# Two-stage generators for the RWKV blocks of a hybrid decoder layer, interleaved block by block, and the attention output kept in DRAM

## The chip, the cores and the metric

The kernel runs on all 8 cores of one Trainium2 chip. Each core has a tensor engine (PE, with its weight loads listed as PEld), a vector engine (DVE), a scalar engine (ACT), GpSimd (POOL), a sync engine (SP) that here only issues DMAs, an on-chip memory (SBUF), and eight PSUM banks of 128 x 512 float32, which the code calls `pb[0]` to `pb[7]`. Every engine works through its own queue in the order in which the program wrote it; semaphores tie the queues together. The cores do not talk to each other: core c computes prompt c and samples 4c to 4c+3. The metric is the device time of the slowest core, in microseconds (us).

## The reference

One decoder layer on a prompt of 2048 tokens (per core) and on 4 sample tokens. The normalised input is projected; one part of the columns goes through three groups of windowed attention, another through RWKV-7 time mixing; both results are projected, gated and merged, and a SwiGLU feed-forward network follows.

```python
def rwkv7_time_mix(p, prev, wkv0, lw):
    xm = pf + (shifted - pf) * lw['mu_shift']            # token shift
    r, k, v, xw, xa, xg = split_cols(xm, ...)
    log_w = -softplus(-(lw['w0'] + tanh(xw) @ lw['w2'])) - 0.5
    decay = exp(-exp(log_w))
    a = sigmoid(lw['a0'] + xa @ lw['a2'])
    gate = sigmoid(xg) @ lw['g2']
    ...
    def step(S, inp):
        sa = einsum('bhij,bhj->bhi', S, -kk_t)
        S = S * w_t + sa * (kk_t * a_t) + v_t * k_t      # outer products
        return S, einsum('bhij,bhj->bhi', S, r_t)
    ...                                                  # group norm of y, bonus, times gate

def hybrid_mixer(...):
    ...
    y_a = o_a @ lw['w_proj_a']                           # o_a: the attention output
    y_b = o_b @ lw['w_proj_b']                           # o_b: the time-mixing output
    merged = sigmoid(gate_a) * y_a + sigmoid(gate_b) * y_b
    out = merged @ lw['w_out']
```

The outputs are the layer's result for prompt and samples, the new keys and values, the last projected row (shift) and the last RWKV state.

## The kernel before, in words

The program is one long list of instructions that a small scheduler (`Sched`, line 50) appends to five queues in program order. `S.do`, `S.mm` and `S.dma` take the buffers (`Buf`) that an instruction reads and writes, and add waits for the instructions that wrote or read them last. Nothing is reordered: what is written first in Python stands first in its engine's queue, and a wait holds up all that stands behind it on that engine. All matmuls are recorded under line 150 and all transposes (and the last matmul of a list that is one) under line 149, since these are lines of the helper.

The stages, one after another, with a barrier on all engines and outstanding DMAs between them (`S.barrier`):

- **Normalisation.** The input is normalised and transposed into `hT` (kept to the end).
- **Attention**, 3 groups. Queries go into `QT` (128 x 4 x 2176, bf16), which lives to the end of the program; when all groups are done, `QT` is overwritten by the attention output (lines 618 and 628), read again as `w_proj_a`'s operand (line 1090), and later reused as space for 4 of the 22 feed-forward tiles (`act_tile`, line 1133).
- **RWKV**, `rwkv_pass(hh)`, line 645, once for each half of the 16 heads. The pass first loads its weights and constants, then runs `rwkv_block(c)` for c = 0 to 15 (128 tokens each) and for c = 16, the block of the 4 sample tokens (`isX`).
- **Merge** (lines 1062 to 1105), **output projection** (to 1126), **feed-forward** (to 1185), each with its own weight loads on the POOL queue.

A block `rwkv_block(c)` of the prompt, in program order:

1. Five column groups (line 778): 24 matmuls into bank 0 or 1 in turn (`bk = grp % 2`), then six DVE operations (lines 809 and 812) that form the token shift and write `rT`, `kT`, `vT`, `lw`, `xg`.
2. Tanh and sigmoids on ACT (831 to 833), sixteen small float32 matmuls (834, 836) into banks 2 and 3, eight sigmoids (839, 841), the gate matmuls (843) into bank 4 and the copy to `gate_sb` (845).
3. Running sums on DVE (852), two exponentials on ACT (855, 856).
4. Normalisation of k: DVE (860, 861), one float32 matmul pair into bank 5 (862), DVE (863), logarithm and exponential on ACT (865, 866), five DVE operations (867 to 871).
5. Transposes and operands of the chunk form: `Vtok` (876, 877), `rkT` (878, 879), `bon` (881, 882), `AR` (884, 886), `ARbd` (887, 888), `BT`, `KhT` (889, 890), and `Btok`, `Ktok` (891 to 894).
6. For each of 4 head pairs `a`: two matmuls of 512 columns into banks 0 and 1, masked by DVE into `XS1[a]`, `XS2[a]` (904, 905), a transpose and copy to `L0` (909), three matmuls and a copy to `Ut` (916).
7. The doubling loop, k = 0 to 6 and a = 0 to 3: three matmuls and an ACT copy to `Ut` (933, 128 x 128); for k < 6 also four matmuls into bank 5 or 6 and a DVE copy to `LN` (941, 128 x 512). One pass of this body is called a pair below, since it makes two copies.
8. Output into bank 7, state update `Mst` on DVE (956), `M0bd` on ACT (960, 961).
9. Group norm: lines 1013 to 1030, a chain on DVE with one square and one square root on ACT, then four transposes of `ob` (1032) and the copy into `o_bT` (1034).

The next block's group 0 follows directly in every queue. Steps 1 to 5 are called stage A below, steps 6 to 9 stage B. Only `Mst` and `M0bd` carry anything from one block to the next.

## Time and profile before

| | us |
|---|---|
| median of 2 runs | 5272.01 (5271.45 to 5272.56) |
| the profiled execution, own time | 5273.15 |
| its span on the slowest core (core 1) | 5271.6 |
| spans of the 8 cores | 5253.5 to 5271.6 |
| PE busy | 2869.7 |
| DVE busy | 2450.5 |
| ACT busy | 1388.5 |

The profile is of one execution on the slowest core. Busy time is the sum of an engine's instruction records; matmuls are pipelined, so that a busy PE need not be at its peak. The granted clock is a share of the tensor engine's full 2.4 GHz: 1.00 is 2.4 GHz and 0.50 is 1.2 GHz, and a figure in between is a mean over a stretch that had both. "Idle before" a record says how long the engine stood still before it and, behind the arrow, which engine and line released it.

### The profile page before, as it was taken

The numbers are of one execution on the slowest core, as the hardware profiler recorded it, in microseconds if no ns is written. First come the engines' busy times: TensorE is split into PE (matmuls) and PEld (weight loads), VectorE is DVE, ScalarE is ACT, GpSimd is POOL, SyncE is SP. The second block draws the span as 40 slices with busy tenths as digits, with TensorE's granted clock in tenths as the row PEclk, the third lists the DMA queues.
The fourth block names the chain that finished last, engine by engine and source line by source line (L and its number), as shares of the span: only waits on it lengthen the run. The fifth ranks groups of instructions, "written<-read, shape, count | busy, mean of one in ns | idle before, by whom it ended". The sixth has DMA issues, their size and how long they took to land.

```text
span 5271.6 us, 66454 instructions; the slowest of 8 cores (5253.5 to 5271.6 us)
## 1 busy us (share of the span) xinstructions
PE 2869.7 (54%) x20996; PEld 1700.3 (32%) x20996; DVE 2450.5 (46%) x4785; ACT 1388.5 (26%) x3256; POOL 73.3 (1%) x92
## 2 busy tenths in 40 slices
PE   1645736633555545555424555555545359569948
PEld 0312313311333333333313333333333224234423
DVE  3412424333666666666525666666666313222212
ACT  3332322210332333333202333333332012221101
POOL 0000000000000000000000000000000000001100
PEclk9955956655667767677656777767677579789979
DMA  2120201102000000000020000000000120333332
GB/s 75 26 36 15 42 8 46 41 9 39 1 1 1 1 1 1 1 1 1 3 46 1 1 1 1 1 1 1 1 1 2 20 45 1 96 72 37 37 77 103
DMA packets 130297, 117.74 MB, mean 22 GB/s; under 512 B 84227, under 2 KB 111636, under 8 KB 129958
## 3 DMA queue, kind: packets, MB, share of 16 engines
q0 software_dynamic: 76672, 44.05, 6.5%
q1 hardware_dynamic: 53286, 69.44, 4.2%
q8 instruction: 180, 2.95, 0.2%
q14 instruction: 159, 1.30, 0.1%
HBM read 127.76 MB, written 29.76 MB: 30 GB/s over the span
## 4 chain that ended last, share of the span: by engine, by line
DVE 35%; PE 34%; issue 12%; ACT 9%; DMA 7%; DVEq 1%; ACTq 0%; SPq 0%; POOL 0%; POOLq 0%
PE pb L150 31%; DVE t_LN L941 6%; PE pb L149 3%; DVE t_tmix L809 3%; ACT t_PT L536 2%; DVE t_XS L904 2%; DVEq L81 1%; DVE t_Mst L956 1%; DVE t_PM L542 1%; DMA t_E4xst<-x_scr 1%; DMA t_Wd<-w_down 1%; DVE t_S L852 1%; DVE t_t L446 1%; DVE t_vT L812 1%; DVE t_kT L812 1%
## 5 line engine op out<-in xcount | busy, mean ns | idle before, releaser
L941 DVE CAST t_LN<-pb 128x512 bf16<-128x512 f32 x768 | 503.7, 689 | 79.7 <-PE pb L150 54.3
L150 PE MATMUL pb<-t_hT,t_Ws 128*128 128x129 bf16 (+2 forms) x4080 | 326.6, 251 | 107.1 <-DVE t_kT L812 40.3
L150 PEld LDWEIGHTS pb<-t_hT,t_Ws 128*128 128x128 bf16 (+1 forms) x4080 | 304.7, 115 | 126.4 <-issue 122.7
L933 ACT CAST t_U<-pb 128x128 bf16<-128x128 f32 x896 | 237.5, 267 | 349.5 <-PE pb L150 347.6
L150 PE MATMUL pb<-t_LN 128*128 128x128 bf16 x2560 | 253.1, 222 | 117.7 <-DVE t_LN L941 88.7
L150 PE MATMUL pb<-t_W,t_hT 128*128 128x512 bf16 (+1 forms) x1224 | 299.9, 406 | 27.6 <-DMA t_W<-w_in 27.6
L150 PE MATMUL pb<-t_PM,t_Vt 128*64 128x128 bf16 x600 | 72.7, 304 | 340.9 <-DVE t_PM L542 340.9
L542 DVE TENSOR_TENSOR t_PM<-t_PT,t_amask 128x512 bf16<-128x512 bf16 (+1 forms) x192 | 69.9, 364 | 394.3 <-ACT t_PT L536 394.3
L149 PE MATMUL pb<-t_identb,t_ob 128*128 128x128 bf16 (+1 forms) x136 | 19.2, 292 | 415.7 <-DVE t_ob L1030 415.7
L809 DVE TENSOR_SCALAR t_tmix<-pb,t_mu_c 128x128 f32<-128x128 f32 (+1 forms) x480 | 168.1, 350 | 160.1 <-PE pb L150 108.8
L536 ACT ACTIVATE t_PT<-pb 128x256 bf16<-128x256 f32 (+1 forms) x384 | 129.6, 338 | 367.8 <-PE pb L150 350.1
L150 PE MATMUL pb<-t_U,t_identb 128*128 128x128 bf16 x896 | 210.5, 236 | 18.4 <-ACT t_U L933 12.3
L150 PEld LDWEIGHTS pb<-t_LN 128*128 128x128 bf16 x2560 | 157.3, 98 | 175.2 <-issue 173.4
L150 PEld LDWEIGHTS pb<-t_W,t_hT 128*128 128x128 bf16 (+1 forms) x1224 | 141.7, 118 | 163.2 <-issue 43.9
L150 PE MATMUL pb<-t_hT,t_WG 128*128 128x512 bf16 (+1 forms) x880 | 181.3, 348 | 8.4 <-DMA t_WG<-w_gate 8.4
L150 PE MATMUL pb<-t_hT,t_WU 128*128 128x512 bf16 (+1 forms) x880 | 179.9, 346 | 0.0
L831 ACT ACT_TABLE_LOAD x33 | 42.3, 1283 | 514.6 <-DVE t_lw L812 492.9
L150 PE MATMUL pb<-t_U,t_LN 128*128 128x64 bf16 x1536 | 174.2, 197 | 0.0
L904 DVE TENSOR_TENSOR t_XS<-pb,t_rmask 128x512 bf16<-128x512 f32 x128 | 88.5, 692 | 170.7 <-PE pb L150 170.7
L150 PE MATMUL pb<-t_hT,t_Wg 128*128 128x512 bf16 (+1 forms) x640 | 127.6, 353 | 71.2 <-DMA t_Wpb<-w_proj_b 71.2
L150 PE MATMUL pb<-t_lw,t_w2a 64*128 64x128 f32 x544 | 95.3, 403 | 120.8 <-ACT t_lw L831 118.4
L150 PEld LDWEIGHTS pb<-t_PM,t_Vt 128*64 128x64 bf16 x600 | 36.8, 135 | 379.3 <-issue 379.3
(278 smaller groups left out, 5597.6 us busy)
## 6 DMA issues: line engine op xcount, KB each, us to landing
kv_p<-t_kv SPq DMA_DIRECT2D x21, 512.0 KB, 2.7
t_W<-w_in POOLq DMA_DIRECT2D x9, 1024.0 KB, 18.6
x_scr<-t_E2xst SPq DMA_DIRECT2D x17, 512.0 KB
t_E4xst<-x_scr SPq DMA_DIRECT2D x17, 512.0 KB
t_Axst<-x SPq DMA_DIRECT2D x16, 512.0 KB, 3.4
t_E2xst<-x SPq DMA_DIRECT2D x16, 512.0 KB, 4.1
y<-t_E4hb SPq DMA_DIRECT2D x16, 512.0 KB, 2.9
t_KVc<-ck SPq DMA_DIRECT2D x12, 512.0 KB, 14.7
```

What stands on the lines that cost most here:

```text
L81: self.q[eng].append(lambda e, sem=sem, n=n: e.wait_ge(sem, n))
L149: return lambda e: e.transpose(o, i, idn)
L150: return lambda e: e.matmul(sp["out"], lhsT=sp["lhsT"], rhs=sp["rhs"], start=sp.get("start", True), stop=sp.get("stop", True), skip_group_ ...
L446: S.do("vector", lambda e: e.tensor_tensor(out=v4(t1[s][0:np_, :]), in0=v4(src_ps), in1=cos_ap, op=ALU.mult), reads=[B_src, B_tab], writes ...
L536: S.do("scalar", lambda e, u=u, b_=bS[hp], hp=hp, nk=nk: e.activation(out=PT[u][:, hp * 256:hp * 256 + nk * 128], in_=pb[b_][:, 0:nk * 128 ...
L542: S.do("vector", lambda e, pt3=pt3, pm3=pm3, mk3=mk3: e.tensor_tensor(out=pm3, in0=pt3, in1=mk3, op=ALU.mult), reads=[B_PT[u], B_const], w ...
L809: S.do("vector", lambda e, cw=cw, bk=bk, j=j, ct=ct: e.tensor_scalar(out=tmix[0:cw, j, :], in0=pb[bk][0:cw, j * 129:j * 129 + 128], scalar ...
L812: S.do("vector", lambda e, cw=cw, bk=bk, j=j, ct=ct, dst=dst: e.scalar_tensor_tensor(out=dst[0:cw, :], in0=pb[bk][0:cw, j * 129 + 1:j * 12 ...
L852: S.do("vector", lambda e, a=a: e.tensor_tensor_scan(out=cs[:, a, :], data0=ones128[:], data1=sgT[:, a, :], initial=0.0, op0=ALU.mult, op1 ...
L904: S.do("vector", lambda e, a=a, rm=rm: e.tensor_tensor(out=XS1[a][:], in0=pb[0][:, :], in1=rm, op=ALU.mult), reads=[pbB[0], Bc], writes=[B ...
L933: S.do("scalar", lambda e, a=a, q1=q1, bu=bu: e.copy(out=Ut[a][q1][:], in_=pb[bu][:, 0:128]), reads=[pbB[bu]], writes=[B_U[a][q1]])
L941: S.do("vector", lambda e, a=a, q1=q1, bq=bq: e.tensor_copy(out=LN[a][q1][:], in_=pb[bq][:, :]), reads=[pbB[bq]], writes=[B_LN[a][q1]])
```

## The change

`rwkv_block` becomes a generator with two stages. Stage "A" holds steps 1 to 5, stage "B" (in a new function `rwkv_stage_b`) steps 6 to 9. At `yield` a generator hands over to the other one. Stage A of block c + 1 and stage B of block c are written into the queues in turn, piece by piece, A's piece first. Stage A has ten pieces: five groups, an empty one, step 2, step 3, step 4 and step 5. Stage B has twenty: four for step 6, fourteen of two pairs each for step 7, one for step 8 and one for step 9. All that stage A leaves for stage B exists twice. Stage A uses PSUM banks 0 and 1 alone, stage B the others. The DVE copy to `LN` becomes an ACT copy.

The attention output lives in `QT` only during the attention stage; one DMA writes it to DRAM at the end of that stage, ahead of its barrier, and one reads it back in the merge stage. The feed-forward tiles that were in `QT` go to a larger `actT2`.

```diff
@@ buffers
-        QT = sb(st, "QTo", [128, 4, T + 128], BF16)
+        oaT_d = dout("scr_oaT", [128, 4, T + 128], BF16)
+              QT = sb(ph, "QTo", [128, 4, T + 128], BF16)      # attention stage only
...
+              S.dma("sync", oaT_d, QT[:], reads=[B_oaT])
...
-            gamx = sb(ph, "gamx", [128, 4, 129], F32)
-            S.do("vector", lambda e: e.memset(gamx[:], 1.0), writes=[B_gam])
-            AR = sb(ph, "AR", [128, 4, 2, 128], BF16)
-            ARbd = sb(ph, "ARbd", [128, 4, 2, 2, 128], BF16)
-            S.do("vector", lambda e: e.memset(ARbd[:], 0.0), writes=[B_ARbd])
+            gamx2 = [sb(ph, f"gamx{i}", [128, 4, 129], F32) for i in range(2)]
+            for i in range(2):
+                S.do("vector", lambda e, i=i: e.memset(gamx2[i][:], 1.0), writes=[B_gam2[i]])
+            AR2 = [sb(ph, f"AR{i}", [128, 4, 2, 128], BF16) for i in range(2)]
+            ARbd2 = [sb(ph, f"ARbd{i}", [128, 4, 2, 2, 128], BF16) for i in range(2)]
+            for i in range(2):
+                S.do("vector", lambda e, i=i: e.memset(ARbd2[i][:], 0.0), writes=[B_ARbd2[i]])
+            rks = sb(ph, "rks", [128, 512], F32)
...            # BT2, KhT2, Btok2, Ktok2, Vtok2, bon2, gate_sb2 likewise
@@ stage A
-            def rwkv_block(c):
+            def rwkv_block(c, stage):
...
+                pc = c % 2
+                gate_sb, B_gate = gate_sb2[pc], B_gate2[pc]
...
+                if stage == "B":
+                    yield from rwkv_stage_b(c, isX, np_, gate_sb, B_gate, ...)
                     return
                 for grp in range(5):
                     bk = grp % 2
...
+                    yield
                 if isX:
-                    for lt in range(15):
-                        bk = 2 + lt // 4
...
                     for q in range(4):
+                        bk = q % 2
...
-                        S.do("vector", ... tensor_copy(out=bv[0:8, 0:w_], in_=pb[2 + q][0:8, 0:w_]) ...)
+                        S.do("vector", ... tensor_copy(out=s1f[:, 0:w_], in_=pb[bk][0:8, 0:w_]) ...)
...
+                    yield
+                yield
                 ...                                   # tanh, sigmoids
-                S.mm([... pb[2] ... w2a2[0:64] ...]); S.mm([... pb[3] ... w2a2[64:128] ...])
+                S.mm([... pb[0] ... w2a2[0:64] ...]); S.mm([... pb[1] ... w2a2[64:128] ...])
-                S.mm([dict(out=pb[4][:, :], lhsT=xg[:, 0, :], rhs=g2a[:, :], start=True, stop=False),
+                S.mm([dict(out=pb[0][:, :], lhsT=xg[:, 0, :], rhs=g2a[:, :], start=True, stop=False),
...
+                yield
                 ...                                   # running sums, exponentials
+                yield
-                S.mm([dict(out=pb[5][:, :], lhsT=bones[:], rhs=S2...)])
+                S.mm([dict(out=pb[1][:, :], lhsT=bones[:], rhs=S2...)])
...
+                yield
-                pbb = pb[2][:].bitcast(BF16)          # Vtok; rkT and bon: tt, pb[3]
+                pbb = pb[0][:].bitcast(BF16)          # Vtok; rkT and bon: rks, pb[1]
...
@@ stage B
+            def rwkv_stage_b(c, isX, np_, gate_sb, B_gate, gamx, B_gam, Vtok, B_Vtok, ...):
+                if not isX:
                     for a in range(4):
-                        S.mm([dict(out=pb[0][:, :], lhsT=BT[:, a, :], rhs=arbd)], ...)
-                        S.mm([dict(out=pb[1][:, :], lhsT=KhT[:, a, :], rhs=arbd)], ...)
+                        S.mm([dict(out=pb[2][:, :], lhsT=BT[:, a, :], rhs=arbd)], ...)
+                        S.mm([dict(out=pb[3][:, :], lhsT=KhT[:, a, :], rhs=arbd)], ...)
...                                                    # L0: pb[2] -> pb[6]
-                        bw = 3 + a % 2
+                        bw = 4 + a % 2
...
+                        yield
                     for k in range(7):
                         for a in range(4):
...
-                            bu = 3 + (k * 4 + a) % 2
+                            bu = 4 + (k * 4 + a) % 2
...
                             if k < 6:
-                                bq = 5 + (k * 4 + a) % 2
+                                bq = 2 + (k * 4 + a) % 2
...
-                                S.do("vector", lambda e, ...: e.tensor_copy(out=LN[a][q1][:], in_=pb[bq][:, :]), ...)
+                                S.do("scalar", lambda e, ...: e.copy(out=LN[a][q1][:], in_=pb[bq][:, :]), ...)
+                            if a % 2 == 1:
+                                yield
...
+                yield                                 # ahead of the group norm
@@ the loop over blocks
+            def interleave(g1, g2):
+                gens = [g for g in (g1, g2) if g is not None]
+                while gens:
+                    for g in list(gens):
+                        try:
+                            next(g)
+                        except StopIteration:
+                            gens.remove(g)
+
+            interleave(rwkv_block(0, "A"), None)
             for c in range(NB + 1):
-                rwkv_block(c)
+                interleave(rwkv_block(c + 1, "A") if c < NB else None, rwkv_block(c, "B"))
@@ merge stage, feed-forward
+                oaT2 = sb(ph, "oaT", [128, 4, T + 128], BF16)
+                S.dma("sync", oaT2[:], oaT_d, writes=[B_oaT2])
...
-                        S.mm([... lhsT=Wpa[...], rhs=QT[:, kc, oc0:oc0 + n_] ...])
+                        S.mm([... lhsT=Wpa[...], rhs=oaT2[:, kc, oc0:oc0 + n_] ...])
...
-                actT2 = sb(ph, "actT2", [128, 10, T + 128], BF16)
+                actT2 = sb(ph, "actT2", [128, 14, T + 128], BF16)
```

## Rows read from the trace of the kernel before

**Rows 1.** Windows, both RWKV passes: length, busy us, granted clock, DMA.
```profile
1292.30:2598.80 1306.50, 673.21 (x6370) 476.35 (x6371) 830.00 (x1649) 425.38 (x1071) 0.00 (x0) 0.71 0.00 1
2830.00:4136.00 1306.00, 671.81 (x6385) 479.46 (x6383) 828.14 (x1683) 419.82 (x1058) 0.00 (x0) 0.71 0.01 1
```

**Rows 2.** Windows of one block, whole and by step: PE, PEld, DVE, ACT, POOL.
```profile
2431.60:2514.10 82.50, 42.81 (x404) 30.66 (x403) 51.70 (x103) 27.00 (x68) 0.00 (x0) 0.71 0.00 1
2431.60:2448.20 16.60, 9.68 (x120) 8.95 (x118) 10.49 (x30) 2.18 (x3) 0.00 (x0) 0.81 0.01 1
2448.20:2453.20 5.00, 4.97 (x19) 3.74 (x20) 0.05 (x2) 2.80 (x10) 0.00 (x0) 0.50 0.00 0
2453.20:2468.80 15.60, 4.30 (x17) 1.57 (x15) 10.75 (x19) 6.71 (x11) 0.00 (x0) 0.61 0.01 1
2468.80:2480.90 12.10, 8.08 (x45) 3.17 (x44) 5.54 (x10) 4.89 (x12) 0.00 (x0) 0.50 0.00 0
2480.90:2499.50 18.60, 13.88 (x192) 11.66 (x189) 15.95 (x26) 7.18 (x27) 0.00 (x0) 0.92 0.01 3
2499.50:2514.10 14.60, 1.90 (x24) 1.57 (x22) 8.93 (x21) 3.25 (x6) 0.00 (x0) 0.67 0.00 0
```

**Rows 3.** Timeline, PE and DVE, column groups: start, length, instruction, idle before.
```profile
2431.37 5.20 PE L150 MATMUL pb<-t_hT,t_Ws 128*128 128x129 bf16 x48
2437.07 1.54 PE L150 MATMUL pb<-t_hT,t_Ws 128*128 128x129 bf16 x24 [0.49 <-DVE t_rT L812]
...
2434.74 0.35 DVE L812 SCALAR_TENSOR_TENSOR t_rT<-pb,t_omm_c,t_tmix 128x128 f32<-128x128 f32 x1
2435.20 0.35 DVE L809 TENSOR_SCALAR t_tmix<-pb,t_mu_c 128x128 f32<-128x128 f32 x1
```

**Rows 4.** Timeline, DVE and PE, step 6: a mask and the next matmul.
```profile
2391.18 0.69 DVE L904 TENSOR_TENSOR t_XS<-pb,t_rmask 128x512 bf16<-128x512 f32 x1 [1.05 <-PE pb L150]
2392.80 0.61 PE L150 MATMUL pb<-t_ARbd,t_BT 128*128 128x512 bf16 x1
```

**Rows 5.** Groups of the page, and timeline of ACT: copies and their spacing.
```profile
L941 DVE CAST t_LN<-pb 128x512 bf16<-128x512 f32 x768 | 503.7, 689 | 79.7 <-PE pb L150 54.3
L933 ACT CAST t_U<-pb 128x128 bf16<-128x128 f32 x896 | 237.5, 267 | 349.5 <-PE pb L150 347.6
...
2415.06 0.44 ACT L933 CAST t_U<-pb 128x128 bf16<-128x128 f32 x2 [0.53 <-PE pb L150]
2469.93 0.59 ACT L894 COPY t_Btok<-pb 128x512 bf16<-128x512 bf16 x1
2470.41 0.59 ACT L894 COPY t_Ktok<-pb 128x512 bf16<-128x512 bf16 x1
```

**Rows 6.** Timeline, ACT and PE, step 2, and the same matmuls in another block.
```profile
2446.48 1.28 ACT L831 ACT_TABLE_LOAD   x1 [14.23 <-DVE t_lw L812]
2448.23 3.06 PE L150 MATMUL pb<-t_lw,t_w2a 64*128 64x128 f32 x16 [4.05 <-ACT t_lw L831]
2451.22 2.07 PE L150 MATMUL pb<-t_g2a,t_xg 128*128 128x512 f32 x2
2454.30 0.59 ACT L845 COPY t_gate_sb<-pb 128x512 f32<-128x512 f32 x1 [0.98 <-PE pb L150]
...
1307.51 1.68 PE L150 MATMUL pb<-t_lw,t_w2a 64*128 64x128 f32 x16 [2.42 <-ACT t_lw L831]
```

**Rows 7.** Timeline, ACT and DVE, steps 3 to 5.
```profile
2455.25 1.28 ACT L855 ACT_TABLE_LOAD   x1 [0.36 <-DVE t_S L852]
2459.70 0.63 ACT L865 ACTIVATE t_S<-t_S 128x512 f32<-128x512 f32 x1 [2.01 <-DVE t_S L863]
2461.16 0.69 DVE L867 TENSOR_TENSOR t_S<-t_S 128x512 f32<-128x512 f32 x1 [1.55 <-ACT t_S L866]
```

**Rows 8.** Timeline, the sample block's stage A: first matmuls and last copy.
```profile
2599.03 6.49 PE L150 MATMUL pb<-t_hT,t_Ws 128*128 128x128 bf16 x72
2631.89 0.17 ACT L882 COPY t_bon<-pb 128x8 f32<-128x8 f32 x1 [3.95 <-PE pb L150]
```

**Rows 9.** DMA issues (KB, us to landing), a memset, and the merge stage's start.
```profile
kv_p<-t_kv SPq DMA_DIRECT2D x21, 512.0 KB, 2.7
t_KVc<-ck SPq DMA_DIRECT2D x12, 512.0 KB, 14.7
...
1279.40 1.76 DVE L705 MEMSET t_ARbd<- 128x2048 bf16 x1 [0.38 <-issue]
4270.75 6.18 PE L150 MATMUL pb<-t_hT,t_Wg 128*128 128x512 bf16 x16 [71.20 <-DMA t_Wpb<-w_proj_b]
```

More of the change, by code:

```diff
@@ L18 @@
 ELIM = int(os.environ.get("ELIM", "9"))
+PH_STOP = os.environ.get("PH_STOP", "")
 E1LIM = int(os.environ.get("E1LIM", "9"))
@@ L712, in rwkv_pass @@
[L712 to L718 removed]
+            B_VT, B_rk = Buf(), Buf()
+            Btok2 = [sb(ph, f"Btok{i}", [128, 512], BF16) for i in range(2)]
+            Ktok2 = [sb(ph, f"Ktok{i}", [128, 512], BF16) for i in range(2)]
@@ L776, in rwkv_block @@
                 if (isX and DNOX) or (not isX and c >= DNB):
+                    return
+                pc = c % 2
+                gate_sb, B_gate = gate_sb2[pc], B_gate2[pc]
+                gamx, B_gam = gamx2[pc], B_gam2[pc]
+                Vtok, B_Vtok = Vtok2[pc], B_Vtok2[pc]
+                Btok, B_Btok = Btok2[pc], B_Btok2[pc]
+                Ktok, B_Ktok = Ktok2[pc], B_Ktok2[pc]
+                bon, B_bon = bon2[pc], B_bon2[pc]
+                AR, B_AR = AR2[pc], B_AR2[pc]
+                ARbd, B_ARbd = ARbd2[pc], B_ARbd2[pc]
+                BT, B_BT = BT2[pc], B_BT2[pc]
+                KhT, B_KhT = KhT2[pc], B_KhT2[pc]
+                if stage == "B":
+                    yield from rwkv_stage_b(c, isX, np_, gate_sb, B_gate, gamx, B_gam, Vtok, B_Vtok, Btok, B_Btok, Ktok, B_Ktok, bon, B_bon, AR, B_AR, ARbd, B_ARbd, BT, B_BT, KhT, B_KhT)
                     return
@@ L894, in rwkv_block, with rwkv_stage_b @@
                         S.do("scalar", lambda e, pbb=pbb, dstk=dstk: e.copy(out=dstk[:], in_=pbb[:, 0:512]), reads=[pbB[bk]], writes=[B_dk])
+            def rwkv_stage_b(c, isX, np_, gate_sb, B_gate, gamx, B_gam, Vtok, B_Vtok, Btok, B_Btok, Ktok, B_Ktok, bon, B_bon, AR, B_AR, ARbd, B_ARbd, BT, B_BT, KhT, B_KhT):
+                if not isX:
                     if DLIM < 6:
@@ L1059, in build @@
         try:
-          if "stopD" not in debug:
+          if "stopD" not in debug and PH_STOP not in ("B", "D"):
             S.barrier()
```

130 lines of the change are left out of this document (65 added, 65 removed).

## The prediction

> **What bounds the kernel now.** I read the windows by stage first, because the shares of the whole span mix stages with different limits. The 16 prompt blocks of each RWKV pass take 1306 us, so both passes are half of the span, and their busiest engine, DVE, is busy 830 us of 1306 [rows 1]. No engine is full: one block takes 82.5 us (the mean of the 16 is 81.7), of which PE is busy 42.8, DVE 51.7, ACT 27.0 [rows 2]. The block is a chain that hops between engines. Its windows [rows 2] show where: 16.6 us for the five column groups, where DVE works 10.5; 5.0 for step 2; 15.6 for steps 3 to 5, where PE works 4.3; 12.1 for the masks; 18.6 for the doubling loop, where DVE's 24 copies of 0.69 us follow each other almost without a gap [rows 5]; 14.6 for state update and group norm, where PE works 1.9. Stage A is the first three, 37.2 us; stage B is the other 45.3.
>
> **How the new order runs.** Program order is queue order. PE meets, in each of the first rounds, the 24 matmuls of column group i, then step 6 of head pair i. DVE meets the six operations of group i, then the two masks. So I lay a block out from zero, which is the first matmul of group 0, with PE at the clock that the nearest row shows.
>
> Rounds 0 to 3. The 24 matmuls take 2.6 us at the low clock (5.20 for 48) or 1.54 at the high one; DVE's operations stand 0.46 apart, 2.74 for six [rows 3]. The masks wait behind them, though their own matmuls are done. From a mask's start to the next thing PE can take it is 1.6 us (2391.18 to 2392.80), since transpose and state matmuls stand between [rows 4]. Only then can PE start group i + 1, and DVE has nothing until that is done. DVE starts 0.1 after them. One round is 1.62 + 2.7 + 2.74 = 7.06 us. Before, group and masks cost 16.6 / 5 = 3.3 and 12.1 / 4 = 3.0 apart: the round loses the run-ahead that let PE compute group i + 1 under DVE's work on group i. Mask 0 starts at 2.7 + 2.74 + 0.35 (the `Mg` product) = 5.8; group 4 starts at 5.8 + 1.6 + 3 x 7.06 = 28.6 and ends at 31.2.
>
> Rounds 4 and 5. Two rounds of two pairs. The LN copy on ACT: copies of 128 x 512 from PSUM follow each other at 0.48 us (2469.93 to 2470.41), two U copies in a row take 0.44, so the second stands 0.17 behind the first [rows 5]. A pair is 0.48 + 0.17 = 0.65 at best; PE at the low clock needs about 0.75 (seven matmuls of 0.107, from 5.20 / 48). I take 0.72. So moving the copies off DVE makes the loop neither faster nor slower than its 0.69: 24 copies leave an engine that had no better use for the time. Bounds: 0.65, and 0.86 if ACT could not overlap the two copies (0.59 + 0.27). Four pairs and 0.4 for the first hop: 34.5. DVE's work on group 4 lies under it.
>
> Round 6, step 2. ACT loads its table and does the tanh, 1.75 us to PE's start (2446.48 to 2448.23) [rows 6]; before, the load ran under DVE's last operations. 36.3. From there to the end of the sigmoids 4.8 us (to the window border at 2453.2, less the hop) [rows 2, 6]: 41.1. The gate matmuls now share bank 0 with the first sigmoids and wait for them; before they had bank 4 and started at 2451.22. They take 3.1 (to ACT's copy at 2454.30) [rows 6]: 44.2. All this time stage B's pairs stand behind them on PE. Gate copy 0.6, two pairs 1.5: 46.3.
>
> Rounds 7 to 9. Table load 1.28 and two exponentials of nearly 0.6 each on ACT [rows 7]: 48.7, under which PE does round 7 and the norm's matmuls. Two pairs: 50.1. Logarithm and exponential, 1.5 to the start of DVE's next work (2459.70 to 2461.16) [rows 7]: 51.6. From there it is 9.7 us until `Ktok`'s copy is out of the way (2461.16 to 2470.41 and 0.48) [rows 5, 7]; round 8's pairs lie under it, round 9's wait behind it on ACT. 61.3.
>
> Rounds 9 to 19. 14 pairs, 10.1: 71.4. The last four U copies, 1.6 (twice 0.44, and hops like the 0.53 between and behind) [rows 5]: 73.0. State update and group norm, 14.6 as before, with nothing beside them, because stage A has been written out by round 9 and the next stage A stands behind the transposes of `ob` on PE [rows 2]. 87.6.
>
> I take off 1.4 for the clock. Group 4 and four pairs are over 5 us of almost unbroken PE work, about what preceded the rise to the high clock in the column groups, where 5.20 us of work came first [rows 3]. If it holds in step 2, its sixteen matmuls fall from 3.06 to 1.68 [rows 6] and the gate matmuls by as much, 2.8 together; I take half. **86.2 us a block, 3.7 more than 82.5.** 32 times: +118.
>
> Of the clock in rounds 0 to 3: PE works without a break for about 3.9 us a round (2.6 and some 1.3 around it) and then waits about 3. The nearest row is step 6, at 0.50 with PE busy 8.1 of 12.1 us [rows 2]; the column groups ran at the high clock only behind 5.20 us of unbroken work [rows 3]. So I take the low clock. The Trainium skill ("Perfetto Trace Analysis", Matmul Optimizations) says that the matmul engine's power scales with its use and that matmuls should run back to back in batches; by that rule the change, which splits the batch of 48, would leave the low clock everywhere in stage A, 87.6 and not 86.2, or 5462.
>
> **The rest.** Spill: 2176 KB by one DMA ahead of a barrier, with nothing beside it. 512 KB landed in 2.7 us in wide pieces and 14.7 in narrow ones [rows 9]; the spill is wide, so 4.25 x 2.7 = 12 (bound 62). Reading it back is one more DMA on SP, which has no other there; it lies under the 71.2 us in which PE waits for POOL's weight loads [rows 9]: 0, or 12 if it delayed them. The pass's edges: stage A of block 0 stands alone at 37.2, and the sample block's stage A, alone 32.9 before (2599.0 to 2631.9) [rows 2, 8], goes in among block 15's pieces: +4.3 a pass, +9. Its shift rows now go through banks 0 and 1 one after the other and hold PE a few us, and its groups' DVE work is shorter; I leave these against each other. Two more memsets of `ARbd` and `gamx` on DVE ahead of the first copies, 1.76 [rows 9] and about 0.5, twice: +4.5. SBUF moves of `actT2` and new bank numbers in the loop: 0, same instructions. Sum: 118 + 12 + 9 + 4.5 = 144 on the profiled execution's 5273, which stands 1 us over the median: **5417, +2.7%.**
>
> **The rivals.** Two per cent is 105 us and about what a measurement tells from no change: slower from 5377 (a block of 84.9), faster below 5167 (78.4).
> - *Low clock throughout and slow copies:* no credit, pairs of 0.75. 22 pairs are on the path: 87.6 + 0.7 = 88.3, 5484. For it: 0.50 in steps 2 and 6 [rows 2]. Unoverlapped copies add 0.14 x 22 x 32 = 99 to my forecast: 5516.
> - *High clock from the third group on.* Groups 2 to 4 save 1.06 each and step 2 its whole 2.8: 87.6 - 6.0 = 81.6, 5270. For it: once risen, the clock held over waits of about 1.2 us in the column groups. Against it: my waits are about 3 us.
> - *The other side: PE hot all through.* The mechanism is the clock in rounds 0 to 5: groups 0 and 1 save 2.1 more and pairs run at ACT's 0.65 (22 x 0.07 = 1.5). 78.0, 5155. It decides against me if the first group already runs at 1.54. Against it: PE works 1.9 of the 14.6 us just before the first group [rows 2].
> - *Real overlap.* If queues did not hold each other up, stage A would vanish under stage B except for its first 2.7: 45.3 + 2.7 = 48, 4195. The busy times would allow it (DVE keeps 35 us of 48) [rows 2]. The strict order of matmuls behind masks speaks against it. The Trainium skill ("Perfetto Trace Analysis", Optimization Strategy) says that interleaving regimes with different busiest engines may improve performance; this case is what it would mean here.
>
> **How the numbers follow.** Forecast 0.42, low clock 0.22, high clock late 0.21, hot throughout 0.12, real overlap 0.03. Slower: all of the second and most of the first, 0.58. Faster: three quarters of the hot case, which lies at the bound, and the overlap, 0.12. Within 2%: the rest, 0.30. The range runs from near the hot case to the unoverlapped copies, 5190 to 5520; the forecast's own is 5370 to 5460.
>
> **What would show it.** Right: a block period of about 86; group matmuls in runs of 24 at 2.6 us, each released by a mask of the pair before; DVE idle before the first operation of every group, released by PE; `LN` copies on ACT about 0.7 us a pair; the gate matmuls idle before, released by ACT; PE idle through the group norm as now; some 12 us more between attention and RWKV. Wrong: a granted clock near 1.0 in the rounds, a round under 6 us, pairs at 0.86, or group matmuls that start before the masks of the pair before.

## The result, and the profile after

The changed kernel takes 5521.65 us (median of 11 runs, 5503.99 to 5599.99) against 5277.42 (median of 10 runs of the kernel before in the same comparison). The ratio is 1.048, with a 95% interval of 1.044 to 1.052: **slower by 4.8%**. The forecast was 5417, with a range from 5190 to 5520. The direction was right. Between the two profiled executions (5504.22 and 5273.15) the loss is 231 us, where the sum said 144: 87 us more than forecast. The median lies just outside the range. Some runs of either kernel were disturbed and took longer; the medians hold them, and the ratios leave them out.

First the windows of the profile after, in the columns of [rows 1, 2]: both RWKV passes whole (here with the sample block, since its stage A is now among block 15's pieces), then one block and its stretches. The borders of the stretches are those of the new order: rounds 0 to 3, group 4 and the first pairs, step 2, and so on to the group norm.

```profile
1292.40:2825.90 1533.50, 782.81 (x6701) 599.67 (x6701) 623.02 (x1438) 588.34 (x1479) 0.00 (x0) 0.66 0.01 2
2891.00:4422.50 1531.50, 780.70 (x6701) 596.32 (x6701) 622.75 (x1437) 588.20 (x1479) 0.00 (x0) 0.66 0.01 2
...
2472.00:2559.90 87.90, 46.08 (x403) 36.19 (x401) 35.73 (x79) 36.22 (x91) 0.00 (x0) 0.67 0.00 1
2472.00:2500.60 28.60, 15.58 (x127) 12.16 (x125) 13.54 (x33) 2.69 (x8) 0.00 (x0) 0.68 0.00 1
2500.60:2508.80 8.20, 5.59 (x55) 4.91 (x53) 2.08 (x6) 5.12 (x13) 0.00 (x0) 0.68 0.00 0
2508.80:2517.30 8.50, 6.50 (x24) 4.02 (x25) 2.98 (x6) 2.63 (x10) 0.00 (x0) 0.53 0.01 2
2517.30:2524.30 7.00, 4.59 (x44) 3.32 (x41) 0.69 (x1) 6.86 (x16) 0.00 (x0) 0.84 0.00 0
2524.30:2534.20 9.90, 3.13 (x30) 2.40 (x30) 7.17 (x11) 5.68 (x12) 0.00 (x0) 0.61 0.00 2
2534.20:2545.30 11.10, 9.04 (x110) 8.07 (x111) 0.00 (x0) 10.34 (x32) 0.00 (x0) 0.74 0.01 1
2545.30:2559.90 14.60, 1.64 (x26) 1.31 (x23) 9.28 (x22) 2.89 (x5) 0.00 (x0) 0.67 0.00 0
```

A block takes 87.9 us against 82.5 in [rows 2], though DVE has lost 16 us of work (51.7 to 35.7) and no engine is busy for more than 46. The operation that writes `ob` comes once a block, near its end. From one to the next there are 15 intervals between the 16 prompt blocks of each pass; the 30 of both passes have a median of 87.7 (mean 87.8), and before it was 81.3 (mean 81.4). The first stretch is rounds 0 to 3. Here is one and the start of the next, on PE and on DVE (start, length, instruction, idle before):

```profile
2479.46 2.74 PE L151 MATMUL pb<-t_hT,t_Ws 128*128 128x129 bf16 x24
2482.03 0.38 PE L151 MATMUL pb<-t_ARbd,t_BT 128*128 128x512 bf16 x1
2482.25 0.38 PE L151 MATMUL pb<-t_ARbd,t_KhT 128*128 128x512 bf16 x1
2485.86 0.37 PE L150 MATMUL pb<-t_identb,t_XS 128*128 128x128 bf16 x2 [3.23 <-DVE t_XS L936]
...
2486.53 2.62 PE L151 MATMUL pb<-t_hT,t_Ws 128*128 128x129 bf16 x24
```
```profile
2482.38 0.35 DVE L831 TENSOR_SCALAR t_tmix<-pb,t_mu_c 128x128 f32<-128x128 f32 x1 [3.25 <-PE pb L151]
...
2484.92 0.68 DVE L936 TENSOR_TENSOR t_XS<-pb,t_rmask 128x512 bf16<-128x512 f32 x1
2485.52 0.68 DVE L937 TENSOR_TENSOR t_XS<-pb,t_rmask 128x512 bf16<-128x512 f32 x1
2489.33 0.35 DVE L831 TENSOR_SCALAR t_tmix<-pb,t_mu_c 128x128 f32<-128x128 f32 x1 [3.13 <-PE pb L151]
```

PE works 3.8 us, waits 3.2 for the masks, works again; DVE does the same half a turn later and waits 3.2 for the 24 matmuls. Two engines take turns and hardly overlap: 7.07 us a round. Nearly all that this block has lost is here. From the first group matmul to the first matmul of the doubling loop it takes 31.4 us (2472.05 to 2503.45); in the block of [rows 2] the two stretches that this joins took 16.9 (the groups, 2431.37 to 2448.23) and 9.3 (step 6, 2470.66 to 2479.99), so 5.2 us less, where the whole block is 5.6 longer (87.7 and 82.1 from group 0 to group 0). The page shows the same turns over the whole run:

```profile
L974 ACT CAST t_LN<-pb 128x512 bf16<-128x512 f32 x768 | 470.1, 613 | 5.8 <-PE pb L151 4.7
L151 PE MATMUL pb<-t_hT,t_Ws 128*128 128x129 bf16 (+2 forms) x4080 | 459.9, 307 | 8.9 <-DVE t_kT L834 2.4
L831 DVE TENSOR_SCALAR t_tmix<-pb,t_mu_c 128x128 f32<-128x128 f32 (+1 forms) x480 | 168.0, 350 | 539.0 <-PE pb L151 501.3
```

DVE's idle time before the groups' `tmix` operations is 539 us (before it was 160), nearly all of it released by PE; and the same 4080 matmuls are busy 460 us instead of 327, because more of them run at the lower of PE's two clock levels: 24 take 2.6 to 2.9 us in the rounds, where 1.54 was common before [rows 3]. Step 2, on ACT and PE, answers to [rows 6]:

```profile
2507.04 1.28 ACT L857 ACT_TABLE_LOAD   x1
2508.89 2.68 PE L151 MATMUL pb<-t_lw,t_w2a 64*128 64x128 f32 x16 [2.70 <-ACT t_xg L858]
2513.47 2.05 PE L151 MATMUL pb<-t_g2a,t_xg 128*128 128x512 f32 x2 [1.90 <-ACT t_sgT L865]
2517.32 0.59 ACT L871 COPY t_gate_sb<-pb 128x512 f32<-128x512 f32 x1 [3.73 <-PE pb L151]
```

The table load is now in the open (PE waits 2.70), the gate matmuls wait 1.90 for the last sigmoid, and `LN` and `U` copies wait behind the gate copy. Last, the places outside the blocks: the wait for the spill on DVE, PE's wait ahead of the second pass's first matmuls, and the merge's start.

```profile
1228.68 0.91 DVE L645 MEMSET t_o_bT<- 128x1024 bf16 x1 [7.82 <-DMA scr_oaT<-t_QTo]
```
```profile
1292.41 5.33 PE L151 MATMUL pb<-t_hT,t_Ws 128*128 128x129 bf16 x48 [0.47 <-DVE t_ssT L763]
...
2890.97 4.80 PE L151 MATMUL pb<-t_hT,t_Ws 128*128 128x129 bf16 x48 [0.47 <-DVE t_ssT L763]
4499.30 5.28 PE L151 MATMUL pb<-t_hT,t_Wg 128*128 128x512 bf16 x16 [76.82 <-DMA t_Wpb<-w_proj_b]
```

These give the balance of the 231 us. The first pass starts at 1292.41, before at 1292.33: +0.1. It takes 1533.5 us against 1428.8 (1292.33 to 2721.17): +104.7. From the last matmul of the first pass to the first column group of the second it is 65.1 us (2825.91 to 2890.97) against 59.5 (2721.17 to 2780.64): +5.6. The second pass takes 1531.5 against 1418.9: +112.6. The merge starts after 76.8 us of idle PE against 71.2 [rows 9]: +5.6. What follows is 2.4 longer. **217 of the 231 us are in the two passes.**

One figure of [rows 1] has to be put right here. Its second window begins at 2830, but the second pass begins at 2780.64, so the window leaves out half a block at the start and takes in part of the sample block at the end. The 16 prompt blocks of the second pass stand in this one:

```profile
2780.60:4077.40 1296.80, 668.80 (x6373) 473.98 (x6373) 830.55 (x1649) 425.88 (x1071) 0.00 (x0) 0.71 0.00 1
```

That is 81.1 us a block, and 81.7 in the first pass: 81.4 over both.

### The profile page after: what moved, and what is told of

Read it like the earlier page. It is cut to its first block, busy times and chain, and to the rows that moved or that the text cites. A ratio compares the mean times of both kernels' runs of the same rounds, so it can differ in the third digit from the quotient of the medians.

```text
span 5502.6 us, 65376 instructions; the slowest of 8 cores (5484.4 to 5502.6 us)
## 1 busy us (share of the span) xinstructions
PE 2971.8 (54%) x20996; PEld 1864.8 (34%) x20996; DVE 1939.4 (35%) x4021; ACT 1689.2 (31%) x4022; POOL 73.3 (1%) x92
## 4 chain that ended last, share of the span: by engine, by line
PE 38%; DVE 26%; ACT 14%; issue 12%; DMA 7%; DVEq 1%; ACTq 0%; SPq 0%; POOL 0%; POOLq 0%
PE pb L151 35%; ACT t_LN L974 4%; PE pb L150 3%; DVE t_tmix L831 3%; ACT t_PT L538 2%; DVE t_XS L936 2%; DVE t_Mst L991 1%; DVE t_PM L544 1%; DVEq L82 1%; DVE t_t L448 1%; DMA t_E4xst<-x_scr 1%; ACT t_U L966 1%; DVE t_t L450 1%; DMA t_Wd<-w_down 1%; DMA t_Wg<-w_in 1%
## 5 line engine op out<-in xcount | busy, mean ns | idle before, releaser
L974 ACT CAST t_LN<-pb 128x512 bf16<-128x512 f32 x768 | 470.1, 613 | 5.8 <-PE pb L151 4.7
L151 PE MATMUL pb<-t_hT,t_Ws 128*128 128x129 bf16 (+2 forms) x4080 | 459.9, 307 | 8.9 <-DVE t_kT L834 2.4
L151 PEld LDWEIGHTS pb<-t_hT,t_Ws 128*128 128x128 bf16 (+1 forms) x4080 | 419.9, 144 | 17.0 <-issue 16.6
L151 PE MATMUL pb<-t_LN 128*128 128x128 bf16 x2560 | 305.7, 256 | 54.3 <-ACT t_LN L974 47.2
L941 ACT COPY t_L<-pb 128x256 bf16<-128x256 bf16 x128 | 47.7, 372 | 801.6 <-PE pb L150 801.6
L151 PE MATMUL pb<-t_U,t_identb 128*128 128x128 bf16 x896 | 230.9, 259 | 76.7 <-ACT t_U L966 76.7
L150 PE MATMUL pb<-t_identb,t_XS 128*128 128x128 bf16 x256 | 43.5, 266 | 383.6 <-DVE t_XS L936 383.6
L991 DVE SCALAR_TENSOR_TENSOR t_Mst<-pb,t_gamx,t_Mg 64x64 f32<-64x64 f32 x256 | 72.5, 283 | 441.2 <-PE pb L151 418.0
L151 PEld LDWEIGHTS pb<-t_LN 128*128 128x128 bf16 x2560 | 190.8, 113 | 93.4 <-issue 85.9
L151 PE MATMUL pb<-t_U,t_LN 128*128 128x64 bf16 x1536 | 197.4, 216 | 0.0
L151 PE MATMUL pb<-t_hT,t_Wg 128*128 128x512 bf16 (+1 forms) x640 | 126.7, 351 | 76.8 <-DMA t_Wpb<-w_proj_b 76.8
```

Source lines behind the costliest of these rows:

```text
L150: return lambda e: e.transpose(o, i, idn)
L151: return lambda e: e.matmul(sp["out"], lhsT=sp["lhsT"], rhs=sp["rhs"], start=sp.get("start", True), stop=sp.get("stop", True), skip_group_ ...
L974: S.do("scalar", lambda e, a=a, q1=q1, bq=bq: e.copy(out=LN[a][q1][:], in_=pb[bq][:, :]), reads=[pbB[bq]], writes=[B_LN[a][q1]])
L991: S.do("vector", lambda e, a=a, hp=hp, rows=rows, bs=bs: e.scalar_tensor_tensor(out=Mst[rows, a, :], in0=pb[bs][rows, hp * 64:(hp + 1) * 6 ...
```

## The experiments

My theory after the result was this: the loss is the round, in which PE and DVE take turns because group i + 1 of the next block is written behind the masks of pair i, and everything else in the change (spill, copies, banks) is small or a help. Rivals: the low clock is the cause and not a consequence; the `LN` copies on ACT are the loss; the spill is.

"Block" below is the median of the 30 intervals from `ob` to `ob` in the profiled execution.

### Everything but the order

```diff
-                interleave(rwkv_block(c + 1, "A") if c < NB else None, rwkv_block(c, "B"))
+                interleave(None, rwkv_block(c, "B"))
+                interleave(rwkv_block(c + 1, "A") if c < NB else None, None)
```

> The changed kernel, but stage B of block c and then stage A of block c + 1 are written whole, one after the other. All else of the change stays: ACT copies of LN, banks 0 and 1 for all of stage A, doubled buffers, the trip of the attention output through DRAM. My theory (the loss comes from the order of the pieces on PE's queue): a block is stage A as it stands alone at the pass's start, 39.3 us, and stage B at 45.3, so 84.6 against 87.7, and without the extra edge some 5390 us. Rival (the loss comes from the ACT copies and the narrowed banks, not from the order): as slow as the changed kernel, 5500.

Ratio to the kernel before 1.005 (1.001 to 1.009), fastest run 5292; block 81.2. These are the same instructions with the same copies on ACT, the same banks and the same spill, in the old order, and a block takes what it took before. So the order is the whole loss in the blocks, and some nine tenths of the loss in all. The half per cent that is left, which the interval puts just above zero, lies outside the blocks. As medians of the eight cores there are 8 us more between attention and the first pass (61.5 before, 69.6 here), 5 ahead of the merge (70.4 and 75.5) and 12 in the two passes beside their 30 intervals.

I had expected a block of 84.6, as 39.3 for stage A and 45.3 for stage B. The two overlap. [rows 2] has its border at 2468.8, but step 6 begins only at 2470.66, behind stage A's last copy:

```profile
2470.66 0.58 PE L150 MATMUL pb<-t_ARbd,t_BT 128*128 128x512 bf16 x1 [1.08 <-ACT t_Btok L894]
```

So stage A took 39.3 us in the kernel before as well (2431.37 to 2470.66), and stage B 42.8. In this run, counted from the first matmul of group 0, the sixteen matmuls of step 2 start at 16.6 (2361.81) and the gate matmuls at 20.4 (2365.58); before, 16.9 and 19.9 [rows 3, 6]. So the shared bank and the table load cost this block some 0.5 us together. In the rows below (PE) the groups are back to their old pattern: 48 matmuls ahead, then 24 at 1.54 us every 2.7.

```profile
2345.18 4.95 PE L151 MATMUL pb<-t_hT,t_Ws 128*128 128x129 bf16 x48
2350.87 1.53 PE L151 MATMUL pb<-t_hT,t_Ws 128*128 128x129 bf16 x24 [0.74 <-DVE t_rT L834]
2353.61 1.54 PE L151 MATMUL pb<-t_hT,t_Ws 128*128 128x129 bf16 x24 [1.20 <-DVE t_kT L834]
```

### PE one group ahead

The interleave is kept, but group i + 1's matmuls are written ahead of group i's DVE operations, so that PE does them before it waits for the masks.

```diff
+                def group_mm(grp):
                     bk = grp % 2
                     ...
+                group_mm(0)
+                for grp in range(5):
+                    bk = grp % 2
+                    if grp < 4:
+                        group_mm(grp + 1)
```

> The changed kernel, but the 24 matmuls of column group i + 1 are written ahead of DVE's six operations on group i, so that PE has them done when DVE comes to them. Same instructions, same banks. My theory (PE and DVE take turns in rounds 0 to 3 because group i + 1's matmuls stand behind a transpose that waits for the masks, and those behind group i's DVE work): a round falls from 7.1 to 4.1 to 5.0 us and the matmuls of group 4 leave the path, 10 us a block, so about 5185. Rival (PE's own work at the low clock sets the rounds): no change, 5500.

Ratio 0.967 (0.964 to 0.970), fastest 5091.8; block 74.8. One group of run-ahead turns a loss of 6.4 us a block into a gain of 6.5. PE and DVE of this kernel in the rounds:

```profile
2301.38 4.08 PE L151 MATMUL pb<-t_hT,t_Ws 128*128 128x129 bf16 x48
...
2308.62 1.54 PE L151 MATMUL pb<-t_hT,t_Ws 128*128 128x129 bf16 x24
...
2312.71 1.54 PE L151 MATMUL pb<-t_hT,t_Ws 128*128 128x129 bf16 x24
...
2316.44 1.64 PE L151 MATMUL pb<-t_hT,t_Ws 128*128 128x129 bf16 x24
```
```profile
2307.68 0.68 DVE L942 TENSOR_TENSOR t_XS<-pb,t_rmask 128x512 bf16<-128x512 f32 x1
2308.28 0.34 DVE L836 TENSOR_SCALAR t_tmix<-pb,t_mu_c 128x128 f32<-128x128 f32 x1
...
2311.77 0.68 DVE L942 TENSOR_TENSOR t_XS<-pb,t_rmask 128x512 bf16<-128x512 f32 x1
2312.36 0.34 DVE L836 TENSOR_SCALAR t_tmix<-pb,t_mu_c 128x128 f32<-128x128 f32 x1
```

A round is 3.7 to 4.1 us: DVE's next group follows the last mask without a gap, and DVE alone sets the pace (six operations and two masks). Four rounds and group 4's matmuls took 31.4 us in the changed kernel; here PE reaches the doubling loop after 18.8 (2301.38 to 2320.19), which is nearly all of the gain of 12.9 a block. It came out 3 us a block better than expected. PE waits 1 to 2 us in a round instead of 3.2 and runs at the high clock: the granted clock from 2301.4 to 2320.0 is 0.93, where the changed kernel has 0.68. What part of the gain is the clock and what the overlap, this run alone can't tell apart.

### Half the group matmuls

Each group's sum goes over 4 of the 8 pieces of `hT`, so the projections are partial.

```diff
-                        for kc in range(8):
+                        for kc in range(4):
```

> The changed kernel with half of the column groups' matmuls (kc 0 to 3 of 8), so the projections are partial sums; everything else is as it was. My theory: all five groups' matmuls stand bare on the path at the low clock, so 1.3 us less for each, 6.5 a block, about 5296. Rival (DVE's masks and shifts set the rounds and the matmuls hide under them, as they did before the change): within 20 us of 5500.

Ratio 1.007 (1.005 to 1.009), fastest 5302.8; block 81.5. That is 6.2 us less for 60 matmuls fewer, 0.104 us each, about what one takes at the low clock (2.6 us for 24). In the changed kernel's rounds every matmul is on the path in full, which holds if they are serial with DVE and not if they lie beside it. The clock did not rise; 12 matmuls take 1.49 (PE):

```profile
2311.94 1.49 PE L151 MATMUL pb<-t_hT,t_Ws 128*128 128x129 bf16 x12
...
2317.10 0.37 PE L150 MATMUL pb<-t_identb,t_XS 128*128 128x128 bf16 x2 [2.81 <-DVE t_XS L936]
```

### More matmuls, in the waits

24 matmuls of 128 columns, whose result nobody reads, are written into each round where PE would wait for the masks.

```diff
                         S.mm([dict(out=pb[3][:, :], lhsT=KhT[:, a, :], rhs=arbd)], ...)
+                        S.mm([dict(out=pb[7][:, 0:128], lhsT=KhT[:, a, :], rhs=KhT[:, a, :]) for _ in range(24)], reads=[B_KhT], writes=[pbB[7]])
```

> The changed kernel with 24 more matmuls of 128 columns behind the two wide matmuls of every head pair in step 6, into bank 7, whose content is not yet needed there; nothing reads them. They fill PE's wait of 2.8 to 3.2 us in each round (2.6 us at the low clock). If the clock is low there because PE waits: it rises, a group takes 1.55 instead of 2.6 us in rounds 1 to 4 and step 2's float32 matmuls half their time, up to 6 us less a block, so 5320 to 5400 in spite of the added work. Rival (the clock in rounds 0 to 3 doesn't answer to PE's waits, or low clock is not what the groups cost): 5500 to 5540.

Ratio 1.022 (1.019 to 1.025), fastest 5384.1; block 83.8. Work that serves nothing makes the changed kernel faster by 3.9 us a block (87.7 to 83.8); it is still slower than the kernel before. The group matmuls run at one level in some rounds and at the other in others, and the granted clock from 2340.4 to 2370.0 is 0.85 (PE, two rounds):

```profile
2347.65 1.54 PE L151 MATMUL pb<-t_hT,t_Ws 128*128 128x129 bf16 x24
...
2352.86 0.27 PE L150 MATMUL pb<-t_identb,t_XS 128*128 128x128 bf16 x2 [1.90 <-DVE t_XS L937]
...
2353.53 2.79 PE L151 MATMUL pb<-t_hT,t_Ws 128*128 128x129 bf16 x24
```

So the low clock is a part of the loss, and it follows from how much PE stands still in the rounds. A round with its group matmuls at the high clock still takes 5.9 us (2347.65 to the next group at 2353.53), against 3.7 to 4.1 with PE one group ahead. So an estimate for the round of 7.07 us is 1.2 for the clock (7.07 less 5.9) and 2 for the turn-taking (5.9 less 3.7 to 4.1).

### The copies of LN, in the new order and in the old

First back on DVE in the changed kernel (line 974), then the other way round: on ACT in the kernel before (line 941), with nothing else changed.

```diff
-  S.do("scalar", lambda e, ...: e.copy(out=LN[a][q1][:], in_=pb[bq][:, :]), ...)          # changed kernel
+  S.do("vector", lambda e, ...: e.tensor_copy(out=LN[a][q1][:], in_=pb[bq][:, :]), ...)
```
```diff
-  S.do("vector", lambda e, ...: e.tensor_copy(out=LN[a][q1][:], in_=pb[bq][:, :]), ...)   # kernel before
+  S.do("scalar", lambda e, ...: e.copy(out=LN[a][q1][:], in_=pb[bq][:, :]), ...)
```

> The changed kernel with the LN copies put back on DVE; order, banks and buffers stay as changed. I had priced the move at nothing, by comparing a pair on ACT with one on DVE in a loop that runs alone. My theory now: in the interleaved rounds 4 to 9 it isn't nothing, since on DVE the twelve copies of those rounds stand behind stage A's DVE work (group 4, the running sums, the norm's products), and PE waits for them: 3 to 8 us a block more than the changed kernel's 87.7, so 5600 to 5750. Rival (the move is neutral, as I wrote): within 1 us a block, 5470 to 5540.

> The kernel before with one edit: the 24 copies of LN per block go from DVE to ACT, and nothing else changes. My theory: in the old order, where nothing else needs DVE during the doubling loop, the move is worth nothing: the kernel with the whole change but its stages in sequence took 81.1 us a block against 81.7, so I expect 81 to 82 us a block and a time of 5250 to 5290. Rival: the ACT copies are slower by about 0.1 us a pair than DVE's 0.69, as the 0.8 us pairs seen after the change suggest, and something else in the change won that back; then 24 x 0.1 x 32 = 77 us more, 5350.

In the new order: ratio 1.080 (1.071 to 1.088), fastest 5685; block 92.7. In the old order: ratio 0.9995 (0.995 to 1.004), fastest 5251.3; block 80.8. The same move is worth 5.0 us a block in one order and 0.5 in the other. The rows of the copies on the two kernels' pages, the new order first:

```profile
L974 DVE CAST t_LN<-pb 128x512 bf16<-128x512 f32 x768 | 500.1, 685 | 408.2 <-PE pb L151 397.1
```
```profile
L941 ACT CAST t_LN<-pb 128x512 bf16<-128x512 f32 x768 | 483.0, 629 | 6.7 <-PE pb L150 5.5
```

One copy takes nearly the same on both engines (8% less on ACT). What differs is what stands in its queue: on DVE in the new order each copy stands between stage A's operations, which wait for PE, and PE's next matmuls wait for the copy (397 us of idle DVE before these copies, released by PE). So the new order by itself costs 11.4 us a block (81.3 to 92.7), and moving the copies gives back 5.0. Neither rival on the copies holds: in the new order they help, and in the old one they cost nothing.

### The DRAM trip alone

The kernel before, with the attention output written to DRAM ahead of the barrier and read back in the merge stage, and nothing else.

```diff
+        oaT_d = nc.dram_tensor("scr_oaT", [128, 4, T + 128], BF16, kind="Internal").ap()
...
+              S.dma("sync", oaT_d, QT[:], reads=[B_oaT])
               S.barrier()
...
+                S.dma("sync", QT[:], oaT_d, writes=[B_oaT])
```

> The kernel before with the trip through DRAM alone: the attention output is written out ahead of the attention stage's barrier and read back into the same buffer at the start of the merge stage. I priced the write at 12 us and the read at 0, up to 12. Theory: 5285 to 5290 against 5273. Rival (the read delays the weight loads of the merge stage, where PE waited 76.8 us in the changed kernel and 71.2 before): 5295 or more.

Ratio 1.001 (0.998 to 1.004), fastest 5275.5. The wait is there (DVE), and so is a longer idle time ahead of the merge (PE):

```profile
1230.94 0.91 DVE L644 MEMSET t_o_bT<- 128x1024 bf16 x1 [7.79 <-DMA scr_oaT<-t_QTo]
```
```profile
4274.38 6.14 PE L150 MATMUL pb<-t_hT,t_Wg 128*128 128x512 bf16 x16 [75.27 <-DMA t_Wpb<-w_proj_b]
```

The profiled execution is 5.7 us longer (5278.83), which lies within the interval. PE waits 75.3 for the weights where it waited 71.2 [rows 9]; in the changed kernel it was 76.8. The eight cores of each profile say the same: 69.4 to 72.0 us before, 73.4 to 80.2 with the trip alone, 72.2 to 78.2 in the changed kernel. So the trip makes this wait some 5 us longer. That its read-back delays the weight loads is the likely way, but no run has it in another place.

### A better order, and two that are not

The skewed order: PE one group ahead as above; and the four mask pieces of stage B go first, alone, so that the groups stand beside the doubling loop, one group for every two of its pieces.

```diff
+            def skewed(gA, gB):
+                run(gB, 4)
+                for _ in range(5):
+                    run(gA, 1)
+                    run(gB, 2)
+                interleave(gA, gB)
```

> Group i + 1's matmuls ahead of group i's DVE work, and another order of the pieces: stage B's four mask pieces run alone, then each column group of the next block is followed by two pieces (four pairs) of the doubling loop, then the rest in turn. Theory (a piece is hidden where the other stage uses another engine: the groups are DVE work, the loop is PE and ACT work): the five groups cost 3 to 4 us each instead of a round of masks; about 73 us a block, near 5040. Rival (PE's queue serialises whatever the pieces are, and only the two groups' run-ahead counts): no better than 74.8 a block, 5095 or more.

Ratio 0.950 (0.943 to 0.956), fastest 5015.8; block 72.4. **It is the fastest version here: 5% under the kernel before, and its fastest run is 8.9% under that of the changed kernel.** Expected were 73 us a block and 5040. Its window over the groups and the first steps of the doubling loop, in the columns of [rows 2], fits the theory: DVE's group operations meet a stretch in which ACT does the copies and DVE has nothing else, and PE is busy 19.1 of 21.7 us, with a granted clock of 0.91:

```profile
2356.10:2377.80 21.70, 19.06 (x275) 17.07 (x274) 10.49 (x30) 14.41 (x44) 0.00 (x0) 0.91 0.01 2
```

Then the same with more pieces: the group norm is cut in three, and steps 4 and 5 of the next block, of which step 4 is cut in two, are written between its parts (`gA` and `gB` in turn), to fill the 14.3 us at the block's end in which PE works 2 (2404.7 to 2419.0 in the skewed order).

```diff
                 ...                     # skewed, as above, then:
+                run(gA, 2)      # the empty piece, step 2
+                run(gB, 2)
+                run(gA, 1)      # step 3
+                run(gB, 3)      # last pairs, state
+                run(gA, 1)      # step 4, first part
+                run(gB, 1)      # norm, first part
+                run(gA, 1)      # step 4, rest
+                run(gB, 1)      # norm, second part
+                run(gA, 1)      # step 5
                 interleave(gA, gB)
```

> As the order with the groups in the doubling loop, and besides the group norm is cut into three pieces and the norm of k into two, so that steps 4 and 5 of stage A alternate with the group norm of stage B instead of coming before it. Theory: the group norm is a chain of DVE work with waits for ACT, and steps 4 and 5 are chains with waits for PE and ACT, so each fills the other's waits: 8 to 14 us a block less than with the groups' shift alone, about 62 us, near 4700. Rival (both are DVE work, 9 and 9 us, and add up): 2 to 4 us a block less, 4950 or more.

A miss. Block 73.3, fastest run 5063, so a little slower than the skewed order and nowhere near the 62 expected. Both chains are DVE work, as the rival said, and not even its 2 to 4 us came. The rows of DVE show both sides of it:

```profile
2332.49 3.00 DVE L997 SCALAR_TENSOR_TENSOR t_Mst<-pb,t_gamx,t_Mg 64x64 f32<-64x64 f32 x8 [9.21 <-PE pb L151]
2335.52 0.69 DVE L893 TENSOR_TENSOR t_S<-t_kT,t_cols 128x512 f32<-128x512 f32 x1
...
2356.50 0.69 DVE L1074 TENSOR_TENSOR t_ob<-t_tt,t_gate_sb 128x512 bf16<-128x512 f32 x1
```

From 2335.5 to 2356.5 DVE issues 28 operations in 21 us, with three waits of 2.4, 1.5 and 0.5 among them, but before `Mst` it waits 9.2 us for the last pairs, where the skewed order has 1.5. There steps 4 and 5 lay ahead of `Mst`, step 4 between the last pairs. From the start of `Mst` to the next block's `Mg` DVE now takes 24.6 us (2332.49 to 2357.11) and took 13.8 (2404.76 to 2418.55): 10.8 more at the block's end, and some 10 less in the rest of it. The waits filled and the waits opened cancel.

Last, the skewed order with the `LN` copies of half of the doubling steps (12 of 24) on DVE.

```diff
-  S.do("scalar", lambda e, ...: e.copy(out=LN[a][q1][:], ...
+  S.do(["scalar", "vector"][q1], lambda e, ...: (e.tensor_copy if q1 else e.copy)(out=LN[a][q1][:], ...
```

> The skewed order (72.4 us a block) with the LN copies of odd doubling steps (12 of 24) put on DVE, the others left on ACT. My theory: the queue of DVE is the one that both stages share, and every copy on it stands behind or ahead of the column groups' operations; moving all 24 in the interleaved order cost 5 us a block, so half of them costs about 2.5: 74.9 a block, about 5100. Rival: with two engines taking turns the pairs get closer than ACT's 0.65 to 0.8 us, at most to the 0.55 or so of four matmuls and three more at the high clock: 12 x 0.2 = 2.4 us a block less, 70.0, 4940.

Ratio 0.977 (0.975 to 0.979), fastest 5101.6; block 75.1, 2.7 more than with all copies on ACT, as the theory had it. ACT gets 12 copies less and the block gets longer all the same: what counts is what a copy waits behind, and on DVE that is the other stage's work.

## Why the prediction was wrong in size: point by point

- **Rounds 0 to 3, right.** 7.4 us forecast for the first, with the `Mg` product in it, and 7.06 for the others; 7.41, 7.07, 6.96 and 7.13 measured (2472.05, 2479.46, 2486.53, 2493.49, 2500.62). Group 4 at +28.6 forecast, at +28.57 measured (2500.62). Low clock in the group matmuls, as taken: 2.74 us for 24. The half-matmul run shows them on the path in full. That it fits so closely is partly luck: from a group's first matmul to DVE's first operation it is 2.92 us and not 2.7 (2479.46 to 2482.38), from there to the mask 2.54 and not 2.74 (to 2484.92), and the two errors cancel.
- **Rounds 4 to 19, nearly right.** Forecast and measured, from the first matmul of group 0: PE's step 2 36.3 and 36.8; gate matmuls 41.1 and 41.4; gate copy 44.2 and 45.3; DVE after the logarithm 51.6 and 52.3; `Ktok` copied 61.3 and 62.0; `Mst` 73.0 and 73.3; end 87.6 and 87.7. The raw schedule was right to 0.1 us at its end and up to 1.1 late on the way, so this too has some luck in it. The gate copy is late because the second pair of gate matmuls took 1.91 us (2515.31), where the row behind the forecast's 3.1 had 1.12 (2453.09); the last 14 pairs and what follows them made up for it.
- **The clock credit of 1.4, wrong.** I took off half of 2.8 in case the clock rose before step 2. It did rise, in the last pairs ahead of it, where two matmuls took 0.22 us instead of 0.31. But then PE waits 2.70 us, for the last copies of these pairs and for the table load and tanh that I had myself put in the open; the sixteen matmuls take 2.68 here and 3.03 in the median of all blocks, and the window of step 2 has a granted clock of 0.53. I had the wait in the timeline and did not carry it into the clock. 1.4 x 32 = 45 us. The Trainium skill ("Perfetto Trace Analysis", Matmul Optimizations) asks for matmuls back to back in batches. The trace agrees, in step 2 (0.53) as in the rounds (0.68). The 5462 that I had computed beside it is the sum without the credit. The rise and the step's matmuls behind the wait (PE):

```profile
2503.75 0.31 PE L151 MATMUL pb<-t_XS,t_L 128*128 128x128 bf16 x1
...
2505.97 0.22 PE L151 MATMUL pb<-t_XS,t_L 128*128 128x128 bf16 x1
2508.89 2.68 PE L151 MATMUL pb<-t_lw,t_w2a 64*128 64x128 f32 x16 [2.70 <-ACT t_xg L858]
```

- **The baseline of 82.5, wrong: the other half of the miss.** I subtracted the one block that I had laid out, though the mean of 16 stood in the same sentence at 81.7 [rows 1], and over both passes it is 81.4. 1.1 x 32 = 35 us. So the block term is (87.76 - 81.41) x 32 = 203 and not 118. **The failed step is that term: "86.2 us a block, 3.7 more than 82.5"; measured are 87.8, and 6.35 more than 81.4.** The mechanism behind it, turns of 7.06 us at the low clock, was right. Its two parts, the credit and the baseline, account for 80 of the 87 us that were missing (231 - 144); the raw schedule's own error is 5 more, the edges are 5, and the places outside the passes 3 the other way.
- **Copies at nothing, right in the sum, wrong as a reason.** The timeline priced pairs on ACT at 0.72, and 0.64 to 0.80 are seen. But "24 copies leave an engine that had no better use for the time" holds for the old order only (0.5 us a block); in the new one their absence from DVE is worth 5.0. It did not enter the sum, since the sum had both changes at once.
- **Spill +12, memsets +4.5, read-back 0: too much in one place, too little in another.** The spill's wait is 7.8 us and not 12. Yet the first pass starts where it did (1292.41 and 1292.33), since attention's last transposes came 9.4 us earlier in this execution (1220.03 and 1229.40; 1222.31 with the trip alone). That is the spread between cores. In the execution before, PE ends its attention work at 1230.0 on cores 0 and 1, of which core 1 was profiled as the slowest, and at 1215.8 to 1221.8 on the other six; in the changed kernel it does so at 1216.2 to 1223.5 on all eight. From there to the first pass the median of the cores goes from 61.5 to 69.1: 7.5 us, where 14.3 were forecast. Between the passes +5.6 and before the merge +5.6 were forecast at 2.3 and 0. With the 0.1 ahead and the 2.4 behind, the sum is 13.7 against 16.5, near by luck. Of the 5.6 between the passes, too, a part is the choice of core: the median over the cores grew by 1.8 (63.0 to 64.8), near the 2.3.
- **Edges +9.** The two passes grew by 217.3, of which the 30 intervals hold 190.5 (1316.9 - 1226.1 and 1315.95 - 1216.2); 26.8 is left for two blocks' worth (12.7) and the edges: 14 where 9 was forecast. Stage A of block 0 alone took 39.3 (1292.41 to 1331.69) and not 37.2. That is no price of the change: 37.2 was read off a border 1.9 us too early, and up to the first matmul of step 6 the kernel before took 39.3 as well (2431.37 to 2470.66). Twice 2.1 are 4 of the 5 us.
- **The rivals.** The low-clock rival (5484) was closest: its first half, no credit, is what the trace shows, and its pairs of 0.75 lie within the 0.64 to 0.80 seen; its chance of 0.22 was too low against 0.42 for a forecast that needed a clock rise right before a wait. The hot and the late-hot case are excluded by the 0.68 in the rounds. Real overlap did not happen, though the run with PE one group ahead shows that it takes a small change of order to get a part of it (74.8 us a block, where the rival had 48).

## What to carry to other kernels

Interleaving two stages in engines that keep program order can lose time where both alternate between the same two engines, as it did here (87.7 us a block against 81.3). It gained once each engine got its next piece of work written *ahead* of the wait (74.8). Look at one round and add the matmuls, the DVE work and the hops: if the sum equals the period, the engines take turns. Then compare periods with periods: take the mean of many blocks before for the difference, not the one block that was drawn out, and hold every credit for the clock against the wait that stands right before it. The place of a copy (ACT or DVE) had no price of its own here; the order decided what it had to wait behind.
